# Where a decoder layer takes its residual from: x turned a second time, or the normalised transposed x kept in DRAM

**Profiler page.** How to read it: one execution, slowest core, us unless ns; L and a number is a source line. 1 busy time by engine, 2 the same in 40 slices (tenths; PEclk the granted TensorE clock), 3 DMA queues, 4 the chain that set the end, 5 groups by cost and what they waited for, 6 DMA issues and landing times.

```text
span 2880.5 us, 52808 instructions
## 1 busy us (share of the span) xinstructions
PE 2800.9 (97%) x22703; PEld 2729.2 (95%) x22703; DVE 1410.5 (49%) x2130; ACT 890.8 (31%) x1127; POOL 859.6 (30%) x280
## 2 busy tenths in 40 slices
PE   6999999999999999999989999999999999999997
PEld 6988999999999889999979999999989999999997
DVE  4666764663747023322287777777753232322212
ACT  4133223324232133333243444444322222222222
POOL 2433432232336434333300000000034444444431
PEclk9999999999999999999999999999999999999999
DMA  5232332322248434434324344343453323332321
GB/s 190 86 103 93 129 103 71 103 72 87 92 156 293 150 114 133 133 125 133 122 78 147 120 138 132 126 140 119 147 214 118 105 103 132 132 119 89 118 103 60
DMA packets 268733, 354.74 MB, mean 123 GB/s; under 512 B 9706, under 2 KB 199346, under 8 KB 267225
## 3 DMA queue, kind: packets, MB, share of 16 engines
q1 hardware_dynamic: 232067, 296.01, 31.0%
q10 hardware_dynamic: 29262, 30.28, 3.2%
q0 software_dynamic: 7200, 25.30, 2.6%
HBM read 310.55 MB, written 41.19 MB: 122 GB/s over the span
## 4 chain that ended last, share of the span: by engine, by line
PE 84%; issue 5%; DVE 4%; POOL 2%; ACT 2%; DMA 1%; DVEq 1%; ACTq 0%; POOLq 0%; SPq 0%
PE PP L1812 55%; PE PP L2181 18%; PE AB L2181 3%; PE PP L1839 3%; POOL lo L1107 2%; PE AB L1824 1%; PE AB L2072 1%; PE AB L2018 1%; PE AB L2009 1%; DVE prod L1524 1%; DMA qb<-q_scratch 1%; PE AB L1900 0%; DVE craw L1731 0%; ACT AB L754 0%; DVE scS L1464 0%
## 5 line engine op out<-in xcount | busy, mean ns | idle before, releaser
L1107 POOL TENSOR_TENSOR lo<-raw,hi 128x2048 fp32r<-128x2048 f32 x168 | 799.0, 4756 | 1889.0 <-ACT hi L733 1207.2
L733 ACT ACTIVATE hi<-raw 128x2048 fp32r<-128x2048 f32 x168 | 321.3, 1913 | 625.0 <-PE PP L1812 606.9
L1812 PE MATMUL PP<-zh,hi 128*128 128x260 f32 x2080 | 439.1, 292 | 2.0 <-DVE dheld L1319 1.1
L1812 PE MATMUL PP<-fh,hi 128*128 128x260 f32 x2048 | 414.1, 283 | 6.8 <-issue 4.9
L1812 PE MATMUL PP<-zh,lo 128*128 128x260 f32 x2080 | 419.8, 283 | 0.0
L1812 PE MATMUL PP<-zl,hi 128*128 128x260 f32 x2080 | 419.6, 283 | 0.0
L1812 PE MATMUL PP<-fh,lo 128*128 128x260 f32 x2048 | 413.7, 284 | 0.0
L1812 PE MATMUL PP<-fl,hi 128*128 128x260 f32 x2048 | 413.1, 283 | 0.0
L1623 DVE TENSOR_TENSOR lo<-raw,hi 128x1024 fp32r<-128x1024 f32 x224 | 274.3, 1225 | 159.4 <-ACT hi L998 159.3
L1812 PEld LDWEIGHTS PP<-zh,hi 128*128 128x128 f32 x2080 | 320.9, 189 | 20.6 <-issue 17.1
L1764 DVE TENSOR_TENSOR h<-PP,h 128x520 f32<-128x520 f32 x128 | 89.3, 698 | 501.3 <-PE PP L1812 501.3
(11 more groups left out here) (385 smaller groups left out, 5278.0 us busy)
## 6 DMA issues: line engine op xcount, KB each, us to landing
raw<-in_w_in_dram SPq DMA_DIRECT2D x36, 2048.0 KB, 8.3
raw<-in_w_up_dram SPq DMA_DIRECT2D x32, 2048.0 KB, 9.1
raw<-in_w_down_dram SPq DMA_DIRECT2D x32, 2048.0 KB, 8.1
ffn_scratch<-stg SPq DMA_DIRECT2D x32, 520.0 KB, 2.8
craw<-ffn_scratch SPq DMA_DIRECT2D x16, 1040.0 KB, 6.3
raw<-in_w_out_dram SPq DMA_DIRECT2D x8, 2048.0 KB, 9.6
gates_scratch<-gst ACTq DMA_DIRECT2D x32, 260.0 KB, 3.4
raw<-in_w_attn_out_dram SPq DMA_DIRECT2D x8, 1024.0 KB, 5.3
```

The source lines that it names most:

```text
L733: act.activation(part(hi, kind, u), raw_unit(kind, u), ACT.Copy).then_inc(hi_done, 1)
L1107: pool.tensor_tensor(part(lo, kind, u), raw_unit(kind, u), part(hi, kind, u).bitcast(F32), ALU.subtract)\
L1812: mm = pe.matmul(PP[:, slot, f, 0:HC], w[:, k, P * e:P * e + P], a[:, f, :], start=(k == 0 and n == 0), stop=(k == nk - 1 and n == 2))
```

**Old kernel.**

- time, median of 3 runs: 2883.55 us (2879.41 to 2884.71)
- the profiled execution, own time: 2882.25 us
- its span: 2880.5 us
- granted TensorE clock, mean: 0.993
- TensorE busy: 2800.9 us (97%)
- VectorE busy: 1410.5 us (49%)
- ScalarE busy: 890.8 us (31%)
- GpSimd busy: 859.6 us (30%)
- chain that ended last: TensorE 84%, issue 5%, VectorE 4%

**Reference program.**

```python
def rms_norm(x, g):
    y = xf * lax.rsqrt(jnp.mean(xf * xf, axis=-1, keepdims=True) + EPS)
    return (y * g).astype(x.dtype)

z = rms_norm(x, norm_mix_g)
q, k, v, qi, ki, wi, u, ga, gb = in_project(z, w_in)
...
merged = sigmoid(ga + b_gate[0]) * ya + sigmoid(gb + b_gate[1]) * yb
h = x + einsum('btd,de->bte', merged, w_out)          # x is the residual
z = rms_norm(h, norm_ffn_g)
h = h + einsum('btf,fd->btd', square(relu(z @ w_up)), w_down)
```

**Modification.** At the start VectorE, after the low part of z, also copies each turned tile of the normalised x from PSUM into one of two staging slots (`xhat`), and SyncE stores it to DRAM (`x_dram`). A slot is written again only after its store has landed, and a PSUM bank is turned into again only after the copy. Before the output product four loads of four tiles each bring the normalised x into `z2`. VectorE builds diagonal matrices of the root mean squares, TensorE multiplies them by a matrix of ones once, so that every partition holds the root mean square of each token, and VectorE multiplies each tile by it before the product is added. The second turn of x, its loads and ScalarE's copies are gone.

```diff
--- before.py
+++ after.py
@@ -200,9 +200,11 @@
     gax = at("gax", [P, 2, 2, HC], F32, SM + 9632)
     ga = (gab[:, 0], gax[:, :, :, :])
     gb = gab[:, 1]
-    xres = at("xres", [P, 2, 4, P], F32, SM + 1312)
+    xhat = at("xhat", [P, 2, 2, HC], F32, R2C + 28224)
+    rmsb = at("rmsb", [P, 2, HC], F32, SM + 1312)
+    rmsd = at("rmsd", [P, 4, P], F32, SM + 11712)
+    rmss = at("rmss", [4, 2, 4], F32, SM + 1312 + 2080)
     sq = at("sq", [P, 2, 2, HC], F32, SM + 1312 + 4096)
-    xress = at("xress", [4, 2, 2, P], F32, SM + 11712)
     ssum = at("ssum", [P, 2, HC], F32, SM + 9632)
     rvar = at("rvar", [P, 2, HC], F32, SM + 11712)
     Sall = at("Sall", [P, 2, P], F32, SM + 5472)
@@ -276,6 +278,7 @@
     p_dram = nc.dram_tensor("pooling_scratch", [P, NJ * 2 * HC], F32, kind="Internal").ap()
     q_dram = nc.dram_tensor("q_scratch", [NB, AW], F32, kind="Internal").ap()
     sn_dram = nc.dram_tensor("snew_scratch", [NB, NH], F32, kind="Internal").ap()
+    x_dram = nc.dram_tensor("x_scratch", [KD, P, 2 * HC], F32, kind="Internal").ap()
     h_dram = nc.dram_tensor("residual_scratch", [KD, P, 2 * HC], F32, kind="Internal").ap()
     f_dram = nc.dram_tensor("ffn_scratch", [2 * UP_SETS, P, 2 * HC], F32, kind="Internal").ap()
     pn_dram = nc.dram_tensor("pnew_scratch", [NB, NH], F32, kind="Internal").ap()
@@ -391,8 +394,8 @@
     s_mh = sem("merged_high")
     s_ml = sem("merged_low")
     s_xr = [sem("x_residual_in0"), sem("x_residual_in1")]
-    s_xrt = sem("x_residual_transposed")
-    s_xrd = sem("x_residual_drained")
+    s_xrt = sem("x_transposed_copied")
+    s_xrd = sem("root_mean_squares_spread")
     s_hsq = sem("h_squared")
     s_hss = sem("h_squares_summed")
     s_hst = [sem("residual_stored0"), sem("residual_stored1")]
@@ -582,7 +585,9 @@
                 sp.dma_start(tabG[16 * g:16 * g + 16, :],
                              page_table[:, g:g + 1].rearrange("b g -> g b").to_broadcast([16, NB])).then_inc(s_tabg, 16)
         sp.dma_start(st[:, :], st_in.rearrange("b r c -> (b r) c")).then_inc(s_st, 16)
-        sp.wait_ge(s_xT, KD)
+        for m in range(KD):
+            sp.wait_ge(s_xrt, m + 1)
+            sp.dma_start(x_dram[m], xhat[:, m % 2].rearrange("p f c -> p (f c)")).then_inc(s_hst[m % 2], 16)
         sp.dma_start(wpg[:, :, :, :], w_pool_group[0].rearrange("g (k p) n -> p g k n", p=P)).then_inc(s_wpg, 16)
         sp.dma_start(pool_sample[0, :, 0:NSTATE - 1, :], st_in[:, 1:NSTATE, :]).then_inc(s_sto, 16)
         for m in range(1, 4):
@@ -672,7 +677,7 @@
         down_load(0, 1)
         sp.wait_ge(up_done, UP_PRODUCTS - 2)
         for s in range(2):
-            sp.wait_ge(s_hst[s], 16 * (KD // 2))
+            sp.wait_ge(s_hst[s], 16 * KD)
         for e in range(4):
             sp.dma_start(h[:, 4 * e:4 * e + 4].rearrange("p m f c -> p m (f c)"),
                          h_dram[4 * e:4 * e + 4].rearrange("m p c -> p m c")).then_inc(s_hin, 16)
@@ -956,13 +961,13 @@
         merge(last, 1, 0)
 
 
-        def residual_in(m, s):
-            act.dma_start(xres[:, s, :, :], xpr[:, :, bass.ds(m * P, P)]).then_inc(s_xr[s], 16)
-            act.dma_start(xress[:, s, :, :], xsm[:, :, bass.ds(m * P, P)]).then_inc(s_xr[s], 16)
+        def residual_in(e):
+            act.dma_start(z2[:, 4 * e:4 * e + 4].rearrange("p m f c -> p m (f c)"),
+                          x_dram[4 * e:4 * e + 4].rearrange("m p c -> p m c")).then_inc(s_xr[e % 2], 16)
 
         def ffn_input(m):
 
-            act.wait_ge(s_hst[m % 2], 16 * (m // 2 + 1))
+            act.wait_ge(s_hst[m % 2], 16 * (KD // 2) + 16 * (m // 2 + 1))
             act.activation(z2[:, m, :, :], z2[:, m, :, :], ACT.Copy, scale=vecT[:, 16 + m:17 + m]).then_inc(s_z2, 1)
             if m < KH:
                 act.wait_ge(s_z2, m + 1)
@@ -973,10 +978,9 @@
         def residual(m):
             if m < KD - 1:
                 split_high(2 * N_D + m + 1)
-            act.wait_ge(s_xrt, m + 1)
-            act.activation(z2[:, m, :, :], AB[:, 0:2, 0:HC], ACT.Copy).then_inc(s_xrd, 1)
-            if m < KD - 2:
-                residual_in(m + 2, m % 2)
+            if m in (1, 3):
+                act.wait_ge(s_xr[m // 2], 16)
+                residual_in(m // 2 + 2)
             if m == KD - 1:
                 act.wait_ge(pe_halves, 2 * (2 * N_E - 1))
                 for i in range(2):
@@ -1001,10 +1005,9 @@
             act.activation(dst, src, ACT.Copy).then_inc(s_ah, 1)
 
         act.wait_ge(pe_halves, 4 * N_D)
-        hold().then_inc(s_xrd, 1)
+        residual_in(0)
+        residual_in(1)
         act.wait_ge(s_ml, KD)
-        residual_in(0, 0)
-        residual_in(1, 1)
         for m in range(KD):
             residual(m)
         ffn_input(KD - 1)
@@ -1167,6 +1170,8 @@
                 .then_inc(s_kg[b % 2], 16)
 
         pool.wait_ge(s_gid, 1)
+        for s in range(2):
+            pool.wait_ge(s_hst[s], 16 * (KD // 2))
         gather_ki(0)
         gather_ki(1)
         for u in range(2 * N_QI, 2 * N_GA + 1):
@@ -1296,6 +1301,9 @@
             dve.scalar_tensor_tensor(out=zl[:, m, :, :], in0=x_banks(m), scalar=vecT[:, m:m + 1],
                                      in1=zh[:, m, :, :].bitcast(F32), op0=ALU.mult, op1=ALU.subtract)\
                 .then_inc(s_zl, 1)
+            if m > 1:
+                dve.wait_ge(s_hst[m % 2], 16 * (m // 2))
+            dve.tensor_copy(xhat[:, m % 2], x_banks(m)).then_inc(s_xrt, 1)
 
         dve.wait_ge(s_const, 1)
         dve.wait_ge(s_tab, 16)
@@ -1586,10 +1594,23 @@
 
         dve.wait_ge(pe_halves, 4 * N_D)
         dve.wait_ge(s_ml, KD)
-        then(dve.memset(ssum[:, :, :], 0.0))
+        order.mark(dve.memset(ssum[:, :, :], 0.0))
+        order.mark(dve.reciprocal(rms[:, 0:4], rstd[:, 0:4]))
+        then(dve.reciprocal(rms[0:4, 4:6], rstd[0:4, 4:6]))
+        for t in range(4):
+            dve.tensor_scalar(rmsd[:, t], ident[:, :], rms[:, t:t + 1], None, ALU.mult)
+        for f in range(2):
+            ins = dve.tensor_scalar(rmss[:, f], ident[0:4, 0:4], rms[0:4, 4 + f:5 + f], None, ALU.mult)
+        ins.then_inc(s_xrd, 1)
+        dve.wait_ge(s_xrd, 2)
+        dve.tensor_copy(rmsb[:, :, :], AB[:, 0:2, 0:HC]).then_inc(s_xrd, 1)
+        dve.wait_ge(s_xrd, 3)
+
+        def scale_residual(m):
+            dve.wait_ge(s_xr[m // 4 % 2], 16 * (m // 8 + 1))
+            then(dve.tensor_tensor(z2[:, m], z2[:, m], rmsb[:, :, :], ALU.mult))
 
         def add_product(m):
-            dve.wait_ge(s_xrd, m + 2)
             dve.wait_ge(pe_halves, 2 * (2 * N_D + m + 1))
             hm = z2[:, m, :, :]
             dve.tensor_tensor(hm, PP[:, m % 2, :, 0:HC], hm, ALU.add).then_inc(drained[m % 2], 1)
@@ -1652,6 +1673,7 @@
             dve.tensor_tensor(dst, full, high.bitcast(F32), ALU.subtract).then_inc(s_al, 1)
 
         for m in range(KD - 1):
+            scale_residual(m)
             add_product(m)
             add_squares(m)
             if m:
@@ -1659,6 +1681,7 @@
         up_sums(0, SEVENTH)
         up_low(0, 0)
         up_low(0, 1)
+        scale_residual(KD - 1)
         add_product(KD - 1)
         add_squares(KD - 1)
         ffn_input(KD - 2)
@@ -1854,7 +1877,7 @@
 
         def x_turn(m):
             if m >= 3:
-                pe.wait_ge(s_zl, m - 2)
+                pe.wait_ge(s_xrt, m - 2)
             c = slice(P * m, P * m + P)
             bank = x_banks(m)
             for t in range(4):
@@ -2110,16 +2133,13 @@
                      ready=ready if k < 2 else None)
 
 
-        def residual(it, k):
-            def go():
-                pe.wait_ge(s_xr[k % 2], it * 64 + 32 * (k // 2 + 1))
-                pe.wait_ge(s_xrd, it * 4 + (k + 1))
-                for t in range(4):
-                    pe.transpose(AB[:, t // 2, P * (t % 2):P * (t % 2) + P], xres[:, k % 2, t, :], ident[:, :])
-                for f in range(2):
-                    mm = pe.transpose(AB[:, f, HP:HC], xress[:, k % 2, f, :], ident[0:4, 0:4])
-                mm.then_inc(s_xrt, 1)
-            return go
+        def spread_rms():
+            pe.wait_ge(s_xrd, 1)
+            for t in range(4):
+                pe.matmul(AB[:, t // 2, P * (t % 2):P * (t % 2) + P], ones[:, :], rmsd[:, t], start=True, stop=True)
+            for f in range(2):
+                mm = pe.matmul(AB[:, f, HP:HC], ones[0:4, :], rmss[:, f], start=True, stop=True)
+            mm.then_inc(s_xrd, 1)
 
         pe.wait_ge(s_ml, KD - 2)
         for it in range(0, KD // 4):
@@ -2128,7 +2148,7 @@
                     if c >= KD - 2:
                         pe.wait_ge(s_ml, c + 1)
                 unit(2 * N_D + k, "wide", lambda c: (mgh[:, c], mgl[:, c]), [DR_D + (k + 1) // 2, DR_D + k // 2], it,
-                     4, 2, hooks={12: residual(it, k)}, ready=ready if k == 0 else None)
+                     4, 2, hooks={12: spread_rms} if it == 0 and k == 0 else None, ready=ready if k == 0 else None)
 
         def square_sums():
             pe.wait_ge(s_ssum, KD)
@@ -2156,7 +2176,7 @@
                 if pos == SIXTH:
```

(2 more changed lines are left out.)

**Forecast.** The prediction took TensorE to bound the kernel in both places touched; -11.3 us for the output product, +0.7 for small operations, +2 for slots and +2 for first stores gave -6.6 us, 2877 us, range 2871 to 2886 us.

**After the run.** Change in run time: -0.29%.

| | before | after |
|---|---|---|
| time, median of 8 runs | 2882.22 us (2879.41 to 2884.87) | 2872.64 us (2871.28 to 2879.26) |
| ratio to before, 95% interval | | 0.9971 (0.9962 to 0.9980) |
| profiled execution, own time / span | 2882.25 / 2880.5 us | 2879.26 / 2877.5 us |
| granted clock, mean of the profiled execution | 0.993 | 0.990 |
| TensorE / VectorE / ScalarE busy | 2800.9 / 1410.5 / 890.8 us | 2794.6 / 1428.8 / 881.1 us |

The kernel is faster, by 9.6 us of the medians.

What follows compares the result with a forecast made beforehand.

Steps and rivals of the forecast that it cites:

- The main cause: Output product: TensorE never idles there, so turns of x it stops issuing come off the end, 11.3 us saved.
- 15 turns of 0.75 us: Output product: sixteen turns of x go and one spread of similar size comes in, 11.3 us saved.
- The spread of the root mean squares: Output product: one spread on TensorE, priced at about one turn, 0.75 us.
- TensorE was said never to idle there: Output product, 1244 to 1436 us: TensorE never idles, so whatever it stops issuing comes off the end.
- The price at the start: Start of the kernel: 0.7 us for small operations, 2 us for staging slots, 2 us for first stores.
- small operations of VectorE that the last copy delays: Start: TensorE already waits 1.10 us for their end; the last copy adds 0.7 us.
- staging slots that are not free in time: Start: slot used every 3.1 us, copy plus landing 0.8 + 2.6 us; 0.15 us a turn, 2 us over the stage.
- the first stores: Start: they queue behind the state load, and a copy held there holds z's low part; 2 us.
- That the copy fits into VectorE's period: Start: VectorE works 0.76 us of each 1.56 us; a copy of some 0.7 us nearly fills the period but fits.
- The step whose mechanism failed: Start: first stores queue behind the state load, issued at 21.2 us and 11.5 us in flight; 2 us.
- The slower side: Start: stores land at 3.8 us each, 11 us, and the state load holds the first 5 us; +5.4, 2889 us.

**Why the prediction was right on the whole, and where it was wrong.**

The prediction was 2877 us, a gain of 6.6 us; the kernel took 2872.64 us against 2882.22 us, a gain of 9.6 us, in the range and on the side that was forecast. By the trace the output product gave 12.5 us and the start took 3.6 us, which makes 8.9 us.

**The main cause, as forecast: TensorE no longer turns x in the output product.** TensorE is busy through this whole stage but for a wait of 0.57 us at its end, and what it stops issuing comes off the end. The stage lasted 198.7 us before and 186.2 us after. With only this half of the change the kernel took 2868.54 us against 2881.29 us, 12.75 us less. With six transposes of constant tiles put back in each of fifteen units, and neither loads nor ScalarE's copies, the stage lasted 199.0 us again and the kernel took 2885.43 us, 12.8 us more than the changed one. So the loads that went away are worth nothing here, and the copies nothing but the short wait told below.

**Its size was off in three places, of which two partly cancel.** The prediction took 15 turns of 0.75 us, 11.3 us.
- A turn was read as 0.75 us from the gap between two matmul pairs. It costs about 0.83 us: a unit took 12.37 us before, by the distance of its turns, and (186.2 - 1.5) / 16 = 11.54 us after. The gap leaves out what the turn does to the matmuls behind it: the first pair after a turn took 0.34 us (1250.58 to 1250.92 us) in place of 0.24.
- The spread of the root mean squares was priced as one turn, 0.75 us, and costs 1.52 us. It multiplies f32 numbers, and the trace counts two matmuls for each one in the program, where it counts a transpose once.
- Not in the sum at all, as TensorE was said never to idle there: ahead of the next product it had waited 0.57 us for VectorE's low part of the weights, and after the change it goes on without a wait. ScalarE's copy of the turned x, from 1436.29 us, stood directly ahead of the split of the weights, from 1436.79 us, that VectorE needed, and it is gone. With the transposes put back but not the copies, TensorE did not wait there either.

So 16 x 0.83 - 1.5 + 0.7 = 12.5 us, the 0.7 us being the distance from the last matmul pair to the next product, 1438.19 to 1439.15 us before, less the 0.24 us that it is without the wait.

**The price at the start was forecast as 4.7 us and was 3.6 us in the trace.** Its terms were 0.7 us for small operations of VectorE that the last copy delays, 2 us for staging slots that are not free in time, and 2 us for the first stores. The small operations added 0.8 us to TensorE's wait (1.10 to 1.91 us). That the copy fits into VectorE's period was right: with four staging slots in place of two, TensorE waited for no copy and the turns followed at 1.56 us, as before the change; the second weight unit, the first matmuls that wait for those operations, started at 53.09 us (53.06 us before), with 0.6 us more of a wait ahead of it and the full rate of TensorE's matmuls reached about as much earlier. The slots were forecast to cost 0.15 us a turn, on landings of 2.6 us; the stores landed in 2.0 us at the median, most turns lost nothing, and one landing of 4.0 us cost TensorE 0.92 us. This is the term that was too high, 2 us forecast and 0.92 us found.

What the forecast of the start left out is the rate of TensorE's matmuls. With the copies and stores of the start alone added to the kernel before, it took 2887.33 us against 2881.29 us, 6.0 us more (2.3 to 8.1 us by the interval), and its second weight unit started 4.3 us late. TensorE's waits make up 1.4 us of these; the rest is that a turn still took 1.05 us at 37.38 us, where it took 0.60 us from 32.91 us on before the change. The slow rate was there at 32.09 us, ahead of the first wait for a copy, so no run shows that the change causes it. With the changed kernel's stores issued on ScalarE's queue in place of SyncE's, a wait of 1.53 us at 34.4 us was followed by a granted clock of 0.50 from 36 to 40 us, and the second unit started 5.0 us late. So 3.6 us is the price in one execution, and it differs from one to the next.

**The step whose mechanism failed: that the first stores wait because they stand in the queue behind the state load.** The size was near, 2 us forecast and 1.88 us found, and that was luck: with the stores issued on ScalarE's queue the first landed after the same 8.2 us and the kernel took 2874.0 us against 2881.9 us. The hold begins with eight loads of single table entries, half a KB each, issued just ahead of the state load: behind them the transfer engines moved 0 GB/s from 22.8 to 27.5 us, although the state load had been issued at 21.2 us, so it was held itself. With the eight loads left out that stretch had 118 GB/s, the first store landed in 2.0 us, TensorE never waited for a copy, and the kernel took 2871.03 us against 2883.14 us, a gain over the changed kernel that lies within the noise of the times. The state load then was issued at 17.4 us and had landed when the first store was issued. So the table entries are shown to be what set off the late landing; how much of the time from 27.5 us to the landing at 33.8 us the state load adds, with which the store then shared the engines, stays open.

The Trainium skill says, in DMA: Bandwidth & Descriptors, section Issuing engines are not separate DMA queues, that transfers issued by different engines end up on the same 16 DMA engines and interleave; the 8.2 us from either queue agree. The Trainium skill also says, in the same page, section Rules for kernel authors, that a non-contiguous last dimension becomes one descriptor per element; here the transfers of 20 to 36 us had 1235 packets under 512 B with the entries and 127 without, which agrees.

**The slower side did not come.** It was forecast at 2889 us, for stores that land in 3.8 us each, as the stores in the output product do; at the start twelve of the sixteen landed in 2.0 to 2.3 us. In the output product weight loads of 2 MB are in flight beside them, and from 34 to 48 us at the start no other data transfer was issued. That this is the reason was not tested.

What stays open is why TensorE's clock sometimes falls after the start. In the profiled execution of the changed kernel it was granted 0.50 (1.2 GHz) from 60 to 70 us, and from the second weight unit to the first matmul of the indexer scores it took 129.1 us in place of 121.9 us. The wait ahead of that unit was 1.91 us there. With waits of 1.10 us there (the kernel before, and the output half alone) the clock stayed at 1.00 from 60 to 70 us; with 1.70 and 1.71 us it stayed so in two kernels and read 0.90 in a third; with 1.92 and 2.04 us it read 0.50 and 0.73. That looks like an effect of the wait's length, but the waits for the first slot do not fit: 1.88 us at 34.52 us was followed by a clock of 1.00 in the changed kernel, and 1.53 us at 34.38 us by 0.50 with the stores on the other queue. Each is one execution, and no run changed the wait alone, so the cause stays open.

**What to carry to other kernels.**

Moving work away from the engine that bounds a stage is worth its full issue time there, and here that time was better read from the period of the repeating unit than from the gap around one instruction: 0.83 against 0.75 us a turn, because the matmuls behind the turn were held up too. The price of a new staging buffer was set by its worst landings here, not by the median one: two slots sufficed for stores of 2.0 us and failed for those of 8.2 and 4.0 us, and two more slots took TensorE's waits for the copies away without touching their cause. When a transfer lands late, look at what the transfer engines move in that stretch before blaming its queue; here they moved nothing, and another queue did not help. And where TensorE waits at a stage's start, look at its rate behind the wait as well as at the wait.

**What the hardware showed that was not expected.**

- Eight loads of half a KB each, of 4-byte entries, were followed by 4.7 us in which the transfer engines moved nothing (0 GB/s), with a state load of 480 KB already issued, and a store landed after 8.2 us from either of two queues. Without them it was 118 GB/s in the same stretch, and the store landed in 2.0 us.
- How long TensorE's matmuls run at half rate at the start differs between executions with the same instructions ahead. The transposes of a turn took 0.60 us in place of 1.05 from 30.78 us on with four slots, from 32.91 us on in the kernel before, and only from 39.80 us on with the start alone. The granted clock of the profile reads 1.00 in the slow stretches too (20 to 30 us in each of them), so it has to be read from the durations there.
